# Modulation chunks of two layers: four ahead of the prompt's first mixing, twenty beside its retention and scan

## The diff under test

The 24 modulation chunks are no longer a stage of their own. They are a generator of 26 steps that rides on prompt 0, the mixing that had nothing riding: four chunks (shift and scale of layer 0's mixing) ahead of the projections, none beside them, nine chunks beside retention and preparation, eleven beside the scan. The order of the ring is changed to match, and for prompt 0 and the modulation the ring has four slots, two of them in the arena. A chunk's product is now taken with 32 columns of `silT` (30 of them zero), copied by ACT in one piece where DVE had copied four pieces of two partitions, and the bias is added in transposed form. The gates are no longer set in both sequences' full form by the modulation; they stay transposed in `modT` for both layers, and each mixing's merge spreads its own four halves over the partitions (four matmuls against the identity and one ACT copy for each). The parameters of both layers are loaded at the start. The constants come in two parts: 130 columns before the first chunk, the rest after the fourth. In layer 1 the steps of rows that rode on the modulation ride on the normalization (8) and the projections. The diff, cut to its core:

```diff
-RIDE = {"s": {"mod": (-9, -9, 10), "proj": (-9, 62, 39), "ret": (62, 70, 2), "prep": (70, 76, 3), "scan": (76, 116, 24),
+N_MOD = 12 * DEPTH
+MOD_STEPS = N_MOD + 2
+RIDE = {"m": {"norm": (0, 5, 1), "proj": (5, 5, 39), "ret": (5, 11, 2), "prep": (11, 14, 3), "scan": (14, 26, 12),
+              "merge": (26, 26, 60)},
+        "s": {"norm": (-9, -9, 1), "proj": (-9, 62, 39), "ret": (62, 70, 2), "prep": (70, 76, 3), "scan": (76, 116, 24),
               "merge": (116, 158, 60)},
-        "p": {"mod": (0, 24, 10), "proj": (24, 130, 39), "ret": (130, 146, 2), "prep": (146, 160, 3), "scan": (160, 206, 12),
+        "p": {"norm": (0, 8, 1), "proj": (8, 130, 39), "ret": (130, 146, 2), "prep": (146, 160, 3), "scan": (160, 206, 12),
               "merge": (206, 318, 60)}}
...
-        MOD_PARTS = {(0, 0): range(12), (0, 1): range(0), (1, 0): range(10), (1, 1): range(10, 12)}
-        SEQ = []
-        for tag_, l_ in MIXES:
-            SEQ += [("mod", l_, c) for c in MOD_PARTS[l_, FIRST[tag_]]]
+        SEQ = [("mod", 0, c) for c in range(4)] + [("p", 0, c) for c in range(10)]
+        SEQ += [("mod", 0, c) for c in range(4, 12)] + [("mod", 1, c) for c in range(12)]
+        SEQ += [("p", 0, c) for c in range(10, 23)]
+        WIDE = len(SEQ)
+        for tag_, l_ in MIXES[1:]:
             SEQ += [(tag_, l_, c) for c in range(23)]
+        SLOT = [n % 4 if n < WIDE else n % 2 for n in range(len(SEQ))]
+        TURN = [SLOT[:n].count(SLOT[n]) for n in range(len(SEQ))]
+        LAST_IN = [max([m for m in range(n) if SLOT[m] == SLOT[n]], default=None) for n in range(len(SEQ))]
         CHUNK_NO = {e: n for n, e in enumerate(SEQ)}
...
-            return ring[:, n % 2, 0:k * w].rearrange("p (k n) -> p k n", k=k)
+            room = ring[:, SLOT[n], :] if SLOT[n] < 2 else area(14208 + RING * (SLOT[n] - 2), RING)
+            return room[:, 0:k * w].rearrange("p (k n) -> p k n", k=k)
...
+        def pe_mod(pe):
+            def head(g):
+                l, c = divmod(g, 12)
                 w = chunk_here(pe, "mod", l, c)
-                if c >= 2:
-                    pe.wait_ge(sem("mod_row"), 12 * l + c - 1)
+                if g >= 2:
+                    pe.wait_ge(sem("mod_out"), g - 1)
                 for k in range(KT):
                     j = 32 * (k % 4)
-                    ins = nc.tensor.matmul(ps[c % 2][j:j + 2, :], silT[:, 2 * k:2 * k + 2], w[:, k, :],
+                    ins = nc.tensor.matmul(mod_bank(g)[j:j + 32, :], silT[:, k, :], w[:, k, :],
                                            start=(k < 4), stop=(k >= 4), tile_position=(0, j))
                 ins.then_inc(sem("mod_mm"), 1)
-                if c > chunks[0]:
-                    finish(c - 1)
-            finish(chunks[-1])
...
-            for c in chunks:
-                pump("dve", "mod", c)
-                dve.wait_ge(sem("mod_mm"), 12 * l + c + 1)
-                if c >= 2:
-                    dve.wait_ge(sem("mod_spread"), 12 * l + c - 1)
+            def tail(g):
+                pe.wait_ge(sem("mod_row"), g + 1)
                 for j in range(4):
-                    rows = slice(32 * j, 32 * j + 2)
-                    if j == c % 4:
-                        ins = nc.vector.tensor_tensor(mrow[rows, c % 2, :], ps[c % 2][rows, :],
-                                                      bmod[rows, 512 * (c // 4):512 * (c // 4) + 512], ALU.add)
-                    else:
-                        ins = nc.vector.tensor_copy(mrow[rows, c % 2, :], ps[c % 2][rows, :])
-                ins.then_inc(sem("mod_row"), 1)
-                if c > chunks[0]:
-                    dve_mod_out(dve, l, c - 1)
-            dve_mod_out(dve, l, chunks[-1])
-        def dve_mod_out(dve, l, c):
-            dve.wait_ge(sem("mod_spread"), 12 * l + c + 1)
-            kind = c // 2
-            if kind in (2, 5):
-                w = 0 if kind == 2 else 1
-                cols = slice(512 * (c % 2), 512 * (c % 2) + 512)
-                nc.vector.tensor_copy(gate[:, w, 0, cols], ps[2 + c % 2][:, :])
-                nc.vector.tensor_copy(gate[:, w, 1, cols], ps[4 + c % 2][:, :]).then_inc(sem("mod_out"), 1)
-            else:
-                j = (0, 1, None, 2, 3)[kind]
-                nc.vector.tensor_scalar(modT[:, 8 * j + 4 * (c % 2):8 * j + 4 * (c % 2) + 4, :],
-                                        ps[2 + c % 2][:, 0:8].rearrange("p (z s) -> p z s", s=2),
-                                        1.0 if j % 2 else 0.0, None, ALU.add).then_inc(sem("mod_out"), 1)
+                    ins = nc.tensor.matmul(mod_bank(g)[:, 2 * j:2 * j + 2], mrow[:, g % 2, P * j:P * (j + 1)], K("quarter"),
+                                           start=True, stop=True)
+                ins.then_inc(sem("mod_spread"), 1)
+            pe.wait_ge(sem("cond"), 3)
+            head(0)
+            pe_par(pe, 0)
+            yield
+            for g in range(1, 4):
+                head(g)
+                tail(g - 1)
+                yield
+            tail(3)
+            pe_par(pe, 1)
+            yield
+            for g in range(4, N_MOD):
+                head(g)
+                if g > 4:
+                    tail(g - 1)
+                yield
+            tail(N_MOD - 1)
+            yield
+        def act_mod(act):
+            for g in range(N_MOD):
+                act.wait_ge(sem("mod_mm"), g + 1)
+                if g >= 2:
+                    act.wait_ge(sem("mod_spread"), g - 1)
+                nc.scalar.activation(mrow[:, g % 2, :], mod_bank(g), ACT.Copy).then_inc(sem("mod_row"), 1)
+                yield
+                if g == 3:
+                    yield
+            yield
+        def dve_mod(dve):
+            def out(g):
+                l, c = divmod(g, 12)
+                dve.wait_ge(sem("mod_spread"), g + 1)
+                nc.vector.tensor_tensor(modT[:, l, 4 * c:4 * c + 4, :],
+                                        mod_bank(g)[:, 0:8].rearrange("p (z s) -> p z s", s=2),
+                                        biasT[:, l, 4 * c:4 * c + 4].rearrange("p (z o) -> p z o", o=1)
+                                        .to_broadcast([P, 4, 2]), ALU.add).then_inc(sem("mod_out"), 1)
+            dve_par(dve, 0)
+            dve.wait_ge(sem("par_ready"), 1)
+            yield
+            for g in range(1, 4):
+                out(g - 1)
+                yield
+            out(3)
+            dve_par(dve, 1)
+            dve.wait_ge(sem("par_ready"), 2)
+            yield
+            for g in range(4, N_MOD):
+                if g > 4:
+                    out(g - 1)
+                yield
+            out(N_MOD - 1)
+            yield
...
+                if k == 0:
+                    pump("act", "norm", 0)
+                    if nth == 0:
+                        act.wait_ge(sem("mod_out"), 4)
...
             def pe_proj(pe):
+                pump("pe", "norm", 0)
+                consts_here(pe)
...
+                    if z == 0 and nth == 0:
+                        pe.wait_ge(sem("par_ready"), 2)
...
+            def spread_gate(pe, i):
+                w, c = divmod(i, 2)
+                if i >= 2:
+                    pe.wait_ge(sem("gate_set"), at("gate_set", i - 1))
+                for j in range(4):
+                    z = (40 if w else 16) + 4 * c + j
+                    ins = nc.tensor.matmul(ps[4 + i % 2][:, P * j:P * (j + 1)], modT[:, l, z, seq:seq + 1].to_broadcast([P, P]),
+                                           ident, start=True, stop=True)
+                ins.then_inc(sem("gate_spread"), 1)
+            def set_gate(act, i):
+                w, c = divmod(i, 2)
+                act.wait_ge(sem("gate_spread"), at("gate_spread", i + 1))
+                nc.scalar.activation(gate[:, w, seq, 512 * c:512 * (c + 1)], ps[4 + i % 2], ACT.Copy)\
+                    .then_inc(sem("gate_set"), 1)
...
+                        pe.wait_ge(sem("mod_out"), N_MOD)
+                        spread_gate(pe, 0)
+                        spread_gate(pe, 1)
...
+                spread_gate(pe, 2)
+                spread_gate(pe, 3)
...
+                set_gate(act, 2)
+                set_gate(act, 3)
...
-        def program(key, eng, mod, link=None):
-            riding = {"rows": None, "at": 0, "end": 0, "tag": None}
+        def program(key, eng, mods, link=None):
...
-                riding["tag"] = tag
-                mod(eng, l, FIRST[tag], pump)
...
-            sp.dma_start(const[:, :], a["consts"][:, 0:WHERE["reverse"].start]).then_inc(sem("const_in"), 16)
-            sp.dma_start(X[:, 0, :], a["x_prompt"][0]).then_inc(sem("x_in"), 16)
-            sp.dma_start(X[:, 1:3, :], a["x_sample"][0].rearrange("(t p) d -> p t d", p=P)).then_inc(sem("x_in"), 16)
+            soon = WHERE["quarter"].stop
+            sp.dma_start(const[:, 0:soon], a["consts"][:, 0:soon]).then_inc(sem("const_in"), 16)
             for n, (kind, l, c) in enumerate(SEQ):
-                if n >= 2:
-                    chunk_released(sp, n - 2)
```

(82 more changed lines are left out.)

89 lines of the change are left out of this document (24 added, 65 removed).

## What the kernel has to compute

```python
for l in range(DEPTH):
    mod_ctx = (silu(c_ctx) @ w_mod[l] + b_mod[l])[None, None, :]
    y_prompt, (nk, nv, sr, sw) = trunk_layer(y_prompt, mod_ctx, p, None)
    mod_lat = (silu(c) @ w_mod[l] + b_mod[l])[:, None, :]
    y_sample, _ = trunk_layer(y_sample, mod_lat, p, caches)

def trunk_layer(x, mod, p, ctx):
    sh_a, sc_a, gt_a, sh_f, sc_f, gt_f = jnp.split(mod, 6, axis=-1)
    h = layer_norm(x) * (1.0 + sc_a) + sh_a
    t, new_ctx = token_mix(h, p, ctx)      # projections, attention, retention, RWKV scan, merge
    x = layer_norm(DEEPNORM_ALPHA * x + gt_a * t, p['ln_a_g'], p['ln_a_b'])
    h = layer_norm(x) * (1.0 + sc_f) + sh_f
    f = peer(h, ...)                       # 128 gathered expert rows for each token, of u and of v
    return layer_norm(DEEPNORM_ALPHA * x + gt_f * f, p['ln_f_g'], p['ln_f_b']), new_ctx
```

## Where the time went without the edit

| What | Before |
|---|---|
| Median of 3 runs | 3951.41 us (3942.88 to 3960.61) |
| The profiled execution: its time, its span | 3959.06 us, 3957.3 us |
| PE, DVE, POOL, ACT busy, share of the span | 67%, 62%, 43%, 16% |
| Moved by DMA, mean rate over the span | 1077.34 MB, 272 GB/s |
| Chunks of w_mod | 24 of 2 MB |
| First and last matmul of the layer 0 and layer 1 chunks | 19.6 us; 1295.1 to 2399.0 us |
| DMA rate at 180 to 200, 240 to 260, 300 to 320, 340 to 360 us | 272, 2, 13, 299 GB/s |

### One profiled run, no edit

How to read it: one execution, slowest core, us unless ns; L and a number is a source line. 1 busy time by engine, 2 the same in 40 slices (tenths; PEclk the granted TensorE clock), 3 DMA queues, 4 the chain that set the end, 5 groups by cost and what they waited for, 6 DMA issues and landing times.

```text
span 3957.3 us, 51649 instructions
## 1 busy us (share of the span) xinstructions
PE 2632.3 (67%) x20431; PEld 1697.2 (43%) x20431; DVE 2438.0 (62%) x5668; ACT 637.6 (16%) x1734; POOL 1713.6 (43%) x1738
## 2 busy tenths in 40 slices
PE   5869678557797457565676776785577951565556
PEld 1868556447685133221543334564576740111111
DVE  4252388897734886645653216898887369667551
ACT  0141212231102022103210001113211021010100
POOL 1000325434410355656565533354344116777774
PEclk8979889668898668877888887896788975767678
DMA  9505669746664889998789987686467639999997
GB/s 341 189 29 194 174 205 325 292 160 228 222 252 159 295 294 328 331 331 323 246 305 355 341 292 189 224 319 249 162 228 272 223 125 346 409 409 409 410 409 295
DMA packets 346465, 1077.34 MB, mean 272 GB/s; under 512 B 30466, under 2 KB 34696, under 8 KB 346096
## 3 DMA queue, kind: packets, MB, share of 16 engines
q0 software_dynamic: 231168, 829.37, 58.6%
q1 hardware_dynamic: 115056, 244.67, 17.1%
HBM read 1070.25 MB, written 3.67 MB: 271 GB/s over the span
## 4 chain that ended last, share of the span: by engine, by line
PE 31%; DVE 25%; DMA 24%; POOL 9%; issue 8%; ACT 2%; DVEq 0%; SPq 0%; ACTq 0%; POOLq 0%
DMA arena<-in_peer_v,arena 15%; POOL arena L2041 8%; DVE arena L2098 5%; PE row_sum L2191 5%; DMA arena<-in_peer_u,arena 4%; PE pair L584 4%; PE pair L1567 4%; DVE row_sum L2111 3%; DMA ring<-in_w_in 3%; PE pair L1580 3%; PE pair L1295 2%; PE pair L1676 2%; DMA ring<-in_w_mod 2%; PE pair L1303 1%; DVE arena L1875 1%
## 5 line engine op out<-in xcount | busy, mean ns | idle before, releaser
L2041 POOL DMA_INDIRECT arena<-in_peer_u,arena x768 | 763.6, 994 | 927.9 <-DVE arena L2098 688.2
L2041 POOL DMA_INDIRECT arena<-in_peer_v,arena x768 | 828.7, 1079 | 668.2 <-DVE row_sum L2111 267.1
L2191 PE MATMUL row_sum<-arena 128*32 128x512 f32 x2048 | 728.2, 795 | 558.6 <-DMA arena<-in_peer_v,arena 446.1
L2098 DVE CUSTOM_DVE_ANT_1 arena<-arena,hT 128x1024 f32<-128x1024 f32 x512 | 621.1, 1222 | 310.8 <-DMA arena<-in_peer_u,arena 305.4
L2191 PEld LDWEIGHTS row_sum<-arena 128*32 128x32 f32 x2048 | 122.3, 127 | 1114.8 <-issue 600.9
L584 PE MATMUL pair<-hT,ring 128*128 128x256 f32 (+1 forms) x2496 | 486.7, 357 | 86.7 <-DVE arena L608 73.4
L584 PEld LDWEIGHTS pair<-hT,ring 128*128 128x128 f32 x2496 | 417.1, 210 | 167.7 <-DVE arena L608 78.7
L2098 DVE CUSTOM_DVE_ANT_0 arena<-arena,pair 128x1024 f32<-128x1024 f32 x256 | 308.4, 1217 | 197.3 <-DMA arena<-in_peer_u,arena 194.1
L2111 DVE SCALAR_TENSOR_TENSOR row_sum<-arena,row_sum 128x1024 f32<-128x1024 f32 x254 | 326.4, 1285 | 33.1 <-DMA arena<-in_peer_v,arena 28.6
L1567 PE MATMUL pair<-hT,ring 128*128 128x128 f32 (+1 forms) x1536 | 267.9, 337 | 21.2 <-DMA ring<-in_w_in 20.6
L1567 PEld LDWEIGHTS pair<-hT,ring 128*128 128x128 f32 x1536 | 240.9, 197 | 56.8 <-DMA ring<-in_w_in 22.5
(11 more groups left out here) (338 smaller groups left out, 3769.8 us busy)
## 6 DMA issues: line engine op xcount, KB each, us to landing
ring<-in_w_in SPq DMA_DIRECT2D x60, 2048.0 KB, 13.9
ring<-in_w_mod SPq DMA_DIRECT2D x24, 2048.0 KB, 9.3
ring<-in_w_br SPq DMA_DIRECT2D x12, 2048.0 KB, 7.9
ring<-in_w_out SPq DMA_DIRECT2D x8, 2048.0 KB, 9.4
ring<-in_peer_wq SPq DMA_DIRECT2D x8, 2048.0 KB, 8.0
arena<-in_peer_u,arena POOLq DMA_INDIRECT x768, 7.6
arena<-in_peer_v,arena POOLq DMA_INDIRECT x768, 8.8
ring<-in_w_in SPq DMA_DIRECT2D x4, 1536.0 KB, 15.6
```

Source lines behind the costliest of these rows:

```text
L2041: pool.indirect_dma_start(rowbuf[i % NB], None, v_rows if which else u_rows, bass.IndirectOffsetOnAxis(ap=offset, axis=0))\
L2098: nc.vector.tensor_tensor_reduce(row, row, tile_rows(t), 1.0, 0.0, ALU.mult, ALU.add, row_dot[t][:, k:k + 1]).then_inc(sem("u_used"), 1)
L2191: ins = nc.tensor.matmul(row_acc[c][32 * g:32 * g + 32, :], strip[n % 2][:, g, :], rows[g][:, 512 * c:512 * (c + 1)], start=(n == 0), stop ...
```

## Measured

Change in run time: -2.3%.

The kernel after the change took 3862.23 us in the median (3859.22 to 3865.7, 4 runs), the kernel before 3953.77 us beside it (3942.88 to 3960.61, 4 runs). The ratio is 0.9772, with a 95% interval of 0.9755 to 0.9789: about 91 us less. The spans of the two profiled executions (from the first to the last instruction) are 3861.3 and 3957.3 us, 96.0 us apart.

The account below looks back on a forecast made before the run. Weights were taken to bound the start, DMA running while PE waits to about 100 us, and PE the projections. 3951 - 63 + 60 - 50 - 12 + 7 = 3893 us, with prefetch's 5 us 3888; 3838 to 3935 us, 8 in 10.

Parts of the forecast that it names:

- The start: Ahead of prompt 0's projections: four chunks and short constants open them at about 38 us instead of 101, 63 us gained.
- The projections: Prompt 0's projections: about 107 us, bound by PE, and unchanged.
- Prompt 0's retention to scan: Twenty chunks move in; their DMA, some 119 us, fits, but PE and the dependent chain make the stretch 60 us longer.
- The 5.05 us: PE's price for each chunk in prompt 0: 3.2 us of product and 1.85 us of turning, 101 us for twenty.
- the overlap that the prediction hoped for: Prompt 0's preparation: PE, busy 6.33 of 20 us, has room for chunks; no separate size given.
- Layer 1 ahead of prompt 1: Taking away the ten chunks there gains 50 us, their 59 us of DMA less some; selection and rows stay.
- The two chunks ahead of sample 1: Layer 1, before sample 1: taking these two away gives 12 us.
- The gates and the deeper prefetch: Gates spread in four merges cost about 7 us net; deeper prefetch in prompt 0's merge may give 5 us.
- The strongest way to the other side: Scan serializes with its chunks, 120 us for twenty, layer 1 gives back only 20 us: 3983 us; slower had chance 0.06.

## Looking back

### Why the prediction was right, and where its reasons were not

The prediction gave 3888 us (3838 to 3935) with 0.84 for faster by over 0.5%; 3862 us is faster and inside. The start held, and so did the view that TensorE's work would be the price beside prompt 0; the reason for layer 1 did not, and that its size came out near was luck.

**The main cause.** Twenty modulation chunks (blocks of 2 MB of weights with their matmuls and copies) left three places where other work waited for them, and went beside prompt 0's retention, preparation and scan, where they cost less. At the start the projections of prompt 0 came behind twelve chunks: up to 105 us the chain of waits was 61.7% transfers of modulation chunks and 19.6% their products; with four chunks and 130 columns of constants ahead they begin at 43.3 us instead of 104.4. That is 61.1 us. How much of it is the shorter constants no run separates. With layer 1's twelve chunks left out of the kernel before, and the rows that ride there arranged as after the change, it took 3887 us against 3956, 69 us less. Both gains are paid for in prompt 0's retention, preparation and scan, which grew from 126.1 to 178.0 us. Layer 1's twelve are 29 to 37 us of that (with them left out of the kernel after it took 3834 us against 3862, 29 us by medians and 37 by ratios; prompt 0's merge began 32.8 us earlier). So layer 1 nets some 33 to 40 us. The rest, the kernel before against the kernel after with layer 1's chunks left out of both, 3887 against 3834, is 53 us. In the traces 39.2 us of it are the earlier start, 61.1 us, less the 21.9 us by which prompt 0's stages are longer with layer 0's eight chunks alone (148.0 against 126.1); the rest no run splits.

**The start (predicted 63 us).** Right in size, 61.1 us, and the trace bears the reason out: 61.7% of the chain up to 105 us was the chunks' transfers. No run cut those alone. The projections, put at about 107 us, stayed as long as they were, 92.3 us from first to last matmul before and 91.1 after, with DMA at up to 387 GB/s beside them.

**Prompt 0's retention to scan (predicted 60 us longer).** Measured 51.9 us. It was right that TensorE's work and not DMA would be the price: with the twenty transfers cut to an eighth of their bytes the scan was as long (98.0 us), and the kernel took 3865 us. The term's size was built wrongly. It took 5.05 us of PE for each chunk, 101 us for twenty, and put the stretch at 60 us without a sum that leads there. The 5.05 us came from the stage ahead of prompt 1, where PE idled between pieces and its granted clock was 0.50 to 0.75 of full speed. In the scan the granted clock is 0.97, the product's matmuls last 598 ns instead of 942, and the chain shows 1.85 + 0.98 = 2.83 us for a chunk. Eleven of them are 31 us, and the scan with its way to the merge went from 67.4 to 98.0 us. The Trainium skill ("TensorE: Matmul & The Clock Gate", section "The mechanism") says that tiles of the array in different positions overlap, and that matmuls start and end in strict program order. The trace agrees with the first: sixteen records of 598 ns, 9.6 us laid end to end, fill 1.85 us in four positions. It agrees with the second in that the solve's matmuls start only behind the chunk's: its first at 238.31 us, where the turning that began at 237.33 us has run for 0.98 us. In retention and preparation the overlap that the prediction hoped for was small: nine chunks made the stretch 21.3 us longer (80.0 against 58.7), though PE had been busy only 26.82 us of it. Cutting the transfers did not shorten it either (80.3 us). Which of PE's order and the stops of ACT and DVE for the chunks' copies and sums weighs more there was not tried.

**Layer 1 ahead of prompt 1 (predicted 50 us, by transfer time).** This is the step that failed: "I take the chunks' 59 us of DMA, less some". The gain in the traces was 62.5 us, from sample 0's merge to prompt 1's, but transfer time was not its price. With the transfers of layer 1's chunks cut to an eighth the kernel before took 3950 us against 3956. DVE was busy 19.2 to 19.7 of every 20 us there, whether DMA stood at 0.87 to 1.04 or at 0.47 to 0.86. A chunk cost DVE four passes over 2 x 512 elements at 686 ns; in the new form ACT takes one copy of 128 x 512 at about 600 ns. The Trainium skill ("VectorE: DVE Perf Modes", section "Why tensor_reduce can't reduce along partition axis") calls each of the 128 partition lanes an independent pipeline. The trace agrees: the copy of two partitions lasts 686 ns, and the copy of a gate, 128 partitions by 512, lasts 692 ns.

DVE's copies alone were not the price either. With three of the four left out the kernel before took 3940 us against 3951, 12 us by the ratio, though the 36 of them, at 686 ns, last 24.7 us. DVE's share then fell to 14.3 to 15.6 of 20 us, DMA stood at 0.93 to 1.04, and the products waited 23.3 us for transfers, against 12.1 us before and 0.0 us with the small transfers. So two limits stood close together, DVE first and DMA behind it, and each hid the other. The 5 and the 12 us can't be added up to the cost: with the chunks left out wholly, and the rows where they had been, the kernel took 3894 us against 3951, 57 us less. Of those, about 40 us lie ahead of prompt 1's merge and about 19 us at sample 1, by the traces. DVE's whole work for the ten chunks ahead of prompt 1 was 32.4 us there, 27.4 us of it the passes over two partitions; that it, with the transfers behind it, makes up most of the 40 us is argued and not shown, since no run cut both at once. Moving 16 of the rows' steps beside the projections is worth another 13 us by the ratios, 7 by the medians (3887 us).

**The two chunks ahead of sample 1 (predicted 12 us).** Measured 21.3 us in the traces; with layer 1's chunks left out of the kernel before, 22.8 us. The prediction counted transfer time again, 12 us. These two chunks had nothing beside them, and cost a bare chain of dependent steps. The chain of waits of the kernel before, between prompt 1's last rows and sample 1's normalization (start us, length us, what):

```profile
2388.74 5.75 issue
2394.49 1.20 PE pair L420 x5
2395.69 2.32 issue
...
2398.70 0.68 DVE arena L451
2399.39 0.69 DVE arena L448
...
2402.91 0.71 DVE arena L448
...
2403.66 2.00 PE pair L406 x4
2405.68 0.69 DVE gate L463
2406.38 0.60 DVE gate L464
```

From 2388.74 to 2407.01 us, 18.3 us, nothing but the two chunks is on the way: 5.75 us until the first product can start, two products, eight passes of DVE over two partitions each, the matmuls that spread the last gate half over the partitions, and its two copies. In the kernel after, the normalization follows the rows at once. With the transfers cut to an eighth the stretch from prompt 1's merge to sample 1's projections was 359.6 us, against 363.1 with them and 340.3 without the chunks. So DMA was at most a small part of it; 3.5 us is no more than what such stretches differ by from trace to trace.

**The gates and the deeper prefetch (predicted 7 us more, 5 us less).** Both were small. In prompt 0, the scan without layer 1's chunks, but with the first gates spread ahead of the merge, is 2.9 us longer than before; prompt 0's merge to sample 0's projections is 3.0 us shorter than in the kernel before, a stretch that took 133.9 to 135.8 us in traces of kernels that leave it alone. What the gates cost in the other three merges was not measured apart.

The strongest way to the other side had a chunk cost 6 us in the scan and rows that give back only 20 us. It failed on both: a chunk cost 2.83 us in the scan, and the stage ahead of prompt 1 gave back 62.5 us in the traces.

The sum came out 26 us from the measured median because no term was off by more than 13 us. The three large errors have one direction in the time (8 us, 12 us and 9 us too slow), so nothing but their size kept the forecast near; and the 50 us for layer 1 rested on transfers, which were the second limit and not the first.

### What to carry to other kernels

Work that is moved beside a stage whose DMA is idle is still paid on the engine that carries the stage's dependent chain; price it at the durations and the clock of the place it goes to, not of the place it leaves. A DMA share near 1 doesn't show that transfers set the pace: look for an engine that is full in the same window. Where both are nearly full, cutting one alone brings little (5 and 12 us here), and taking the work away whole brings much more (57 us). A DVE copy of 2 partitions cost as much here as one of all 128 (686 and 692 ns), so count passes and elements per partition, and look for the short chains that stand alone between two stages, since nothing hides them there.

### What the runs showed that I had not expected

- 22 MB less of transfers in a stage with DMA at 0.87 to 1.04 moved the time by about 5 us (ratio 0.9988, interval 0.9974 to 1.0002).
- Twenty chunks with an eighth of their bytes, eleven of them beside the scan, left the scan at 98.0 us, the same to 0.1 us as with all of their bytes, though the rate in it fell from 223 to 111 GB/s.
- With 20.6 us of DVE's copies left out ahead of prompt 1 its projections came 13.4 us earlier, and the products' wait for their transfers grew from 12.1 to 23.3 us.
- Prompt 1's projections began 121.1 us earlier, and then took 408.1 us instead of 363.4: of a start that much earlier, 74.6 us were left at the merge.
